# A two-layer diffusion trunk on eight cores: layer 1's mixer starts with its own queries, the last modulation chunk moves into the hole before it, and the loads' homes are handed out in another order

## The chip, the cores and the metric

One Trainium2 chip; the program runs on all 8 of its cores at once. The cores don't exchange data: each runs the same instructions on its own part. Cores 0 to 3 each end with 64 of the 256 latent tokens, cores 4 and 5 with 64 of the 128 context tokens, and cores 6 and 7 repeat cores 0 and 1. The metric is the device time, in microseconds, of the slowest core.

## What is computed

Two layers, each with a mixer and a SwiGLU feed-forward block (FFN), both with a modulated norm ahead of them and a gated residual behind. Layer 0's mixer is a pair of bidirectional recurrences (HGRN2 and mLSTM), layer 1's is windowed attention beside latent attention (MLA).

```python
sh1, sc1, g1, sh2, sc2, g2 = adaln(cond, ada_w[l], ada_b[l])     # silu(cond) @ ada_w + ada_b, 6 chunks of 1024
h = rms_norm(x, norm1_g[l]) * (1.0 + sc1) + sh1
x = x + g1 * mixer(h)
h = rms_norm(x, norm2_g[l]) * (1.0 + sc2) + sh2
x = x + g2 * ((silu(h @ w1) * (h @ w3)) @ w2)
...
qc, kc, vc, cq, ckv, kr = split_cols(h @ w_in_odd)               # layer 1: queries, keys, values, low-rank parts
qm = rms_norm(cq, q_norm_g) @ w_uq ; ckv = rms_norm(ckv, kv_norm_g)
k_nope, v = ckv @ w_uk, ckv @ w_uv                               # then softmax attention, w_out_odd, FFN, final norm
```

## The kernel before

**What a core does.** Layer 0 and the keys and values of layer 1 are computed for all 256 tokens, with tokens along the free axis (X is 128 x 8 x 256). Layer 1's queries, its output projection and its FFN are computed for the core's own 64 tokens only.

**Weights.** About 160 MB are read once. `plan_units` lists them as units of mostly 1 MB, in the order of use, and SyncE (SP, lines 1252 to 1325) issues their loads in just that order, one after the other: at each it waits until the home that the unit gets is free, and whatever stands behind it in the list waits too. Up to layer 1's small matrices the homes are a ring of six buffers `raw` (4 to 10 units are in flight or in use); three units of layer 1 (`in1` 5, 0 and 1, the weights of the queries `cq` and `qc`) go early to buffers far1 to far3. From `out1` on (layer 1's output projection: 4 units, then `up1` 22, `down1` 11) there are 21 homes, dealt out in the order of the list `turn_of`: far0, the homes of `in1` 3, `in1` 2, `uk` and `in1` 4, far1 to far3, four parts of the split buffers, the two of `uq`, and late0 to late6. The late ones lie on tiles of layer 1's mixer; the last four of them are free only when that mixer's last value product is done (`("pv", 7)`).

**Two kinds of matmul.** Weights of a product with 256 tokens are split: ScalarE (ACT, L1372) copies the unit to a rounded high part, GpSimd (POOL, L588) subtracts to get the low part in pieces of 512 columns, of which VectorE (DVE, also L588) takes a share in some units (`vector_share`). The high and low parts are a ring of two (a unit can be split when the unit two places before it has been used). TensorE (PE) then makes three products (L601 to L603). Products with the 64 own tokens, and the modulation, use the weights as loaded (`wide`, L643; `strips`, L726).

**Modulation.** Its 12 chunks of 1024 outputs take four 1 MB units each, 48 in all, numbered n = 0 to 47. 28 are products on PE (`strips`: 16 matmuls and then, for a whole chunk, a copy `take_rows` on DVE, transposes `columns_to` on PE and `biases_to` on DVE). `ADA_PLACES` says where: 8 at the start, 4 between layer 0's first projections ("in0"), 4 in "levels", 8 in "mlstm", 2 and 2 around the norm. The last 20 are made by DVE during FFN 0 (`vada`), from loads that ACT issues into three buffers `vada_raw` (L1420).

**The seam between the layers.** FFN 0's second product runs over m = 0 to 7, each with two units `down0` 2m and 2m+1. ACT splits them ahead (`split_to`), DVE adds the residual and its square (L1933, L1918 to L1928). Then: `stat(2)` on PE (L783) sums the squares; ACT's `norm` makes rstd with Ln and Exp; DVE's `norm` and ACT make the eight tiles of h in turn (L1864, L1402, L1857). Only behind that does DVE cut the own 64 tokens out of X (`queries`, L1911) and make `hq` (`query_norm`). PE goes on with the features `ckv` and `kc` (`first_features`, paced by h), the turned cache, `kr`, `vc`, and then the queries `cq` and `qc` by `wide`, turns, `nope` (the keys from `uk`), scores, values, `out1`. SP's loads of the caches and the second part of the constants (L1258, L1259) stand ahead of `out1` 2 and wait for the last `down0` product.

Of the kernel before, what the change touches and what calls it, by code (L numbers as in the profile page):

```python
# [25 lines left out]
ALU = mybir.AluOpType  # L26
ACT = mybir.ActivationFunctionType
# [116 lines left out]
ADA_PLACES = {"start": 8, "in0": 4, "levels": 4, "mlstm": 8, "mlstm_norm": 2, "norm1": 2, "ffn0": 20}  # L144
# [33 lines left out]
def vector_share(name, i):  # L178

    return 4 if name == "in0" and i < 2 else 2 if (name == "up0" and i >= 2) or (name == "out0" and i == 3) else 1 if name == "down0" else 0  # L180
# [11 lines left out]
def plan_units():  # L192
# [40 lines left out]
    add("in1", 1, DT, 256, 3)  # L233
    add("in1", 1, DT, 256, 2)
# [12 lines left out]
def build(nc, I, O):  # L247
# [8 lines left out]
    with ctx:  # L256
# [8 lines left out]
        def overlay(tensors):  # L265

            with ExitStack() as phase:
# [75 lines left out]
        by_token = of_x[:, FT * TQ:FT * TQ + 512]  # L343
        x_tok, g2_row, y_g, y = (of_hi[:, 512 * i:512 * i + 512] for i in range(4))
# [4 lines left out]
        ada_sum = [[t[:].rearrange("p a b -> p (a b)") for t in (XQ, hq)],  # L349
                   [t[:].rearrange("p a b -> p (a b)") for t in (ht, rstd)]]  # L350
# [116 lines left out]
        signal("roped", "hq_scaled", "hq_ready", "cq_sq", "cq_rstd", "cq_ready", "ckv_t", "ckvhi", "ckv_ready", "cache_ready", "odd_sent",  # L467
# [25 lines left out]
        for u in range(len(units)):  # L493
# [7 lines left out]
            else:  # L501
                first_of_w, first_late = RAW + len(far), RAW + len(far) + len(of_w)
                in_3, in_2, in_4, for_uk, for_uq = (buffer_of[number[name]] for name in (("in1", 3), ("in1", 2), ("in1", 4),
                                                                                 ("uk", 0), ("uq", 0)))
                later = ring_place[split_index[number[("in1", 2)]]]
                turn_of = [RAW, in_3, in_2, for_uk, in_4, *range(RAW + 1, first_of_w), first_of_w + later,
# [25 lines left out]
        first_vada = ada_units("ffn0")[0] // 4  # L532

# [58 lines left out]
        def _(pe):  # L592
# [59 lines left out]
            def back(key, blocks):  # L652

                turn(misc, ("back", key), [(i * P, by_token[0:rows, i * P:(i + 1) * P]) for i, rows in enumerate(blocks)])
# [106 lines left out]
            def modulation(place, first=0, end=None, between=None):  # L761

                for n in ada_units(place)[first:end]:
# [6 lines left out]
                    else:  # L770
                        mm.then_inc(adas.done, 1)
                        release[u] = (adas.done, adas.at[("ada", n // 4)] + 1)
                        columns_to(n // 4)
                    if between is not None:
                        between()
                        between = None

# [303 lines left out]

            stat(2)
            in1 = lambda i: number[("in1", i)]
# [43 lines left out]
            def values(n):  # L1127
# [3 lines left out]
                for k in range(TK // P):  # L1131
                    for x in range(2):
# [6 lines left out]
            first_features([("ckv", 0), ("ckv", 1), ("kc",)], [(in1(3), 0), (in1(3), P), (in1(2), 0)], 24)  # L1139
            pe.wait_ge(S["cache_in"], 16 * 7)  # L1140
            turn(misc, ("cache",), [(0, cin_k[:]), (P, cin_r[:].rearrange("p a b -> p (a b)")),
                                    (2 * P, cin_c[:, 0:P]), (3 * P, cin_c[:, P:2 * P])])
            out = dense.fill(pe, ("kr",))
# [5 lines left out]
            square_sums("ckv_norm", sq, 0)  # L1149
            features(("vc",), in1(2), P)  # L1150
            wide(("cq",), [(half, in1(5 + half), k, 0, (2 - half) * P, hq[:, k, :], 0) for k in range(DT) for half in range(2)],
                 lambda k: pe.wait_ge(S["hq_ready"], k + 1))
            dense.was_read(pe, ("vc",))
            turn(misc, ("v",), [(c * P, rt[:, 0, c * P:(c + 1) * P]) for c in range(NCH)])
# [6 lines left out]
            wide(("qc",), [(half, in1(half), k, 0, 2 * P, hq[:, k, :], 0) for k in range(DT) for half in range(2)])  # L1161
            dense.was_read(pe, ("cq",))
            back("cq", (P, TQ))
# [16 lines left out]
            dense.was_read(pe, ("qc",))  # L1180
            back("qc", (P, P))
            nope(1)
            square_sums("cq_norm", cq_sq, 2)
# [58 lines left out]
        def _(sp):  # L1242
# [11 lines left out]
            for u, (name, i, kt, cols) in enumerate(units):  # L1254
                if (name, i) == ("out1", 2):
# [7 lines left out]
                if last is None:  # L1263
# [4 lines left out]
                    elif u == first_far:  # L1268
                        sp.wait_ge(S["vada_used"], VADA)
# [59 lines left out]
        def _(pool):  # L1329
# [1120 lines left out]
```

## Time and profile before

| | |
|---|---|
| median of 3 timed runs | 658.55 us (657.87 to 673.06) |
| profiled execution, its own time | 662.21 us |
| its span on the slowest core (core 1) | 660.4 us, cores 635.8 to 660.4 us |
| busy on core 1 | PE 583.3, DVE 408.8, ACT 229.6, POOL 251.7 us |
| DMA | 164.02 MB, mean 248 GB/s |
| last `down0` product ends, `pv` 7 frees the last homes, last weights land | at about 495, 575 and 646 us |

How to read it: a span is from the first to the last instruction of a core; the execution's own time is 1.8 us above it. PE is "busy" for as long as a matmul is anywhere in its pipeline, so a stretch that is 4.00 of 4.00 us busy can still be one in which it issues slowly. "DMA share" is the mean busy share of the core's 16 DMA engines.

### The profile page before, as it was taken

What the parts mean: (1) busy time and instruction counts of PE and PEld (TensorE: products, weight loads), DVE (VectorE), ACT (ScalarE), POOL (GpSimd) and SP (SyncE); (2) the same over time, 40 slices, a digit from 0 to 9 for tenths busy, and PEclk for the clock granted to TensorE, in tenths of its full rate; (3) what the DMA queues carried; (4) which work ended last, traced back from release to release, by engine and by line L of the source; (5) the groups of instructions that cost most, each with busy time, mean ns of one, the idle gap of its engine ahead of it and who ended that gap; (6) DMA issues with size and microseconds to landing.
All of it is one profiled execution on the core that took longest, in us unless ns stands there. A gap on an engine that the chain in (4) does not pass through costs nothing.

```text
span 660.4 us, 10980 instructions; the slowest of 8 cores (635.8 to 660.4 us)
## 1 busy us (share of the span) xinstructions
PE 583.3 (88%) x4432; PEld 485.3 (73%) x4432; DVE 408.8 (62%) x668; ACT 229.6 (35%) x381; POOL 251.7 (38%) x188
## 2 busy tenths in 40 slices
PE   1569999699999999989999998999896899989982
PEld 0329888598988769788899997999895766456620
DVE  0547798999930885856998997778448543220001
ACT  0016423431244753253343434333334434310200
POOL 0001857737658033813535434577475200000000
PEclk9857999788888888889999998999897899989997
DMA  7989777375639659979998999998999489999990
GB/s 216 315 276 294 244 242 245 96 241 169 226 129 253 196 176 288 263 211 278 282 287 258 285 284 269 262 297 239 243 249 249 158 252 328 332 309 312 330 334 19
DMA packets 136704, 164.02 MB, mean 248 GB/s; under 512 B 6151, under 2 KB 105294, under 8 KB 136398
## 3 DMA queue, kind: packets, MB, share of 16 engines
q1 hardware_dynamic: 125552, 136.78, 68.9%
q10 hardware_dynamic: 11102, 26.54, 13.6%
q8 instruction: 35, 0.57, 0.3%
q14 instruction: 15, 0.12, 0.1%
HBM read 161.70 MB, written 1.61 MB: 247 GB/s over the span
## 4 chain that ended last, share of the span: by engine, by line
PE 55%; DMA 19%; DVE 10%; POOL 5%; ACT 4%; SPq 3%; issue 2%; DVEq 0%; ACTq 0%; POOLq 0%
PE banks L601 9%; PE banks L643 9%; PE banks L602 8%; PE banks L603 8%; DMA raw<-in_ffn_w 6%; DMA raw<-in_ada_w 6%; POOL w L588 5%; DMA late<-in_ffn_w 3%; PE banks L726 3%; ACT w L1372 3%; SPq L1325 3%; PE banks L909 2%; PE banks L719 2%; PE banks L703 2%; DMA cin_r<-in_cache_mla_krope 2%
## 5 line engine op out<-in xcount | busy, mean ns | idle before, releaser
L588 POOL TENSOR_TENSOR w<-raw,w 128x512 fp32r<-128x512 f32 x167 | 237.2, 1447 | 275.8 <-ACT w L1372 275.8
L601 PE MATMUL banks<-h_hi,w 128*128 128x256 f32 (+1 forms) x600 | 180.2, 300 | 16.7 <-POOL w L588 5.6
L602 PE MATMUL banks<-h_lo,w 128*128 128x256 f32 (+1 forms) x600 | 175.4, 292 | 0.0
L603 PE MATMUL banks<-h_hi,w 128*128 128x256 f32 (+1 forms) x600 | 175.2, 292 | 0.0
L601 PEld LDWEIGHTS banks<-h_hi,w 128*128 128x128 f32 (+1 forms) x600 | 120.9, 201 | 25.9 <-issue 15.4
L1372 ACT ACTIVATE w<-raw 128x2048 fp32r<-128x2048 f32 (+2 forms) x66 | 110.8, 1682 | 77.3 <-PE banks L603 44.1
L602 PEld LDWEIGHTS banks<-h_lo,w 128*128 128x128 f32 (+1 forms) x600 | 121.2, 202 | 0.2
L603 PEld LDWEIGHTS banks<-h_hi,w 128*128 128x128 f32 (+1 forms) x600 | 121.1, 202 | 0.2
L588 DVE TENSOR_TENSOR w<-raw,w 128x512 fp32r<-128x512 f32 (+1 forms) x66 | 82.9, 1289 | 29.0 <-ACT w L1372 28.5
L726 PE MATMUL banks<-raw,cond 128*32 128x256 f32 x448 | 37.8, 468 | 22.7 <-DMA raw<-in_ada_w 22.7
L601 PE MATMUL banks<-u_hi,w 128*128 128x256 f32 x176 | 50.5, 287 | 2.6 <-POOL w L588 2.6
L602 PE MATMUL banks<-u_lo,w 128*128 128x256 f32 x176 | 50.1, 285 | 0.0
L603 PE MATMUL banks<-u_hi,w 128*128 128x256 f32 x176 | 50.1, 285 | 0.0
L726 PEld LDWEIGHTS banks<-raw,cond 128*32 128x32 f32 x448 | 13.5, 125 | 38.1 <-DMA raw<-in_ada_w 18.3
L1961 DVE SCALAR_TENSOR_TENSOR banks<-vada_raw,cond,banks 128x1024 f32<-128x1024 f32 x30 | 38.5, 1284 | 0.5
L601 PEld LDWEIGHTS banks<-u_hi,w 128*128 128x128 f32 x176 | 33.9, 193 | 3.6 <-issue 3.6
L1432 ACT ACTIVATE u_hi<-uf 128x256 fp32r<-128x256 f32 x22 | 9.2, 419 | 74.5 <-DVE uf L1978 74.5
L602 PEld LDWEIGHTS banks<-u_lo,w 128*128 128x128 f32 x176 | 34.0, 193 | 0.0
L603 PEld LDWEIGHTS banks<-u_hi,w 128*128 128x128 f32 x176 | 33.9, 193 | 0.0
L703 PE MATMUL banks<-w,h_hi 128*128 128x512 f32 x64 | 27.0, 422 | 0.0
L705 PE MATMUL banks<-w,h_lo 128*128 128x512 f32 x64 | 26.4, 412 | 0.0
L704 PE MATMUL banks<-w,h_hi 128*128 128x512 f32 x64 | 26.4, 412 | 0.0
(390 smaller groups left out, 891.3 us busy)
## 6 DMA issues: line engine op xcount, KB each, us to landing
raw<-in_ada_w SPq DMA_DIRECT2D x28, 1024.0 KB, 9.7
raw<-in_ffn_w SPq DMA_DIRECT2D x44, 512.0 KB, 10.2
vada_raw<-in_ada_w ACTq DMA_DIRECT2D x20, 1024.0 KB, 10.4
raw<-in_w_in_even SPq DMA_DIRECT2D x18, 1024.0 KB, 9.5
raw<-in_ffn_w SPq DMA_DIRECT2D x16, 704.0 KB, 10.8
raw<-in_ffn_w SPq DMA_DIRECT2D x9, 1024.0 KB, 18.4
late<-in_ffn_w SPq DMA_DIRECT2D x9, 1024.0 KB, 15.5
part<-in_ffn_w SPq DMA_DIRECT2D x8, 1024.0 KB, 18.4
```

Source lines behind the costliest of these rows:

```text
L588: eng.tensor_tensor(low_part(s)[:, at:to], whole_raw(u, at, to), high(s)[:, at:to].bitcast(F32), ALU.subtract).then_inc(S[done], 1)
L601: pe.matmul(out, s_hi, m_hi, start=first and j == 0, stop=False)
L602: pe.matmul(out, s_hi, m_lo, start=False, stop=False)
L603: mm = pe.matmul(out, s_lo, m_hi, start=False, stop=last and j == len(terms) - 1)
L643: mm = pe.matmul(wide_out[0][TQ * half:TQ * half + TQ, to:to + cols], x, w[:, k, at:at + cols], start=n < 2, stop=n >= len(terms) - 2, ski ...
L703: pe.matmul(halves_out[c][:, :], h_hi[:, 4 * i + k, t], w1, start=i == 0 and k == 0, stop=False)
L704: pe.matmul(halves_out[c][:, :], h_hi[:, 4 * i + k, t], w2, start=False, stop=False)
L705: mm = pe.matmul(halves_out[c][:, :], h_lo[:, 4 * i + k, t], w1, start=False, stop=i == 1 and k == 3)
L726: mm = pe.matmul(out[32 * g:32 * g + 32, 0:256], cond[:, 2 * i + k, :], w[:, k, 256 * g:256 * g + 256], start=i == 0 and k == 0, stop=i == ...
L1325: sp.dma_start(to, src).then_inc(raw_in[buffer_of[u]], 16)
L1372: act.activation(high(s)[:, 0:n], whole_raw(u), ACT.Copy)\
L1961: ins = dve.scalar_tensor_tensor(so_far[:, :], w, c, so_far[:, :], ALU.mult, ALU.add)
```

## The change

- **Modulation units.** None is made between layer 0's first projections any more ("in0" 4 to 0), so all later places take chunks that come four units earlier. The last chunk (layer 1's second gate, n = 44 to 47, needed only after the attention) is made on PE in a new place "norm2", beside `stat(2)`: two of its loads go by ACT to `vada_raw` at m = 4 and 5 of FFN 0's second product and are used by `kept_modulation`; two stand in SP's list between `in1` 3 and `in1` 2. Its transposes and biases come later (`columns_to(12)` behind `vc`).
- **Queries first.** DVE cuts X's own tokens out at m = 4 and m = 7, and rstd's right after Exp; `query_norm` makes all of hq before the norm of the 256 tokens. PE's order becomes `cq`, `qc`, `ckv`, turns of both queries, `kc`, cache, sums of squares, `kr`, `vc` and so on; ACT's evacuations follow it (two of them inside its norm).
- **Splitting.** DVE takes two of the four pieces of `in1` 3, ahead of the last residual; POOL waits for the whole norm before its pieces of `in1` 2; ACT splits `in1` 2 and 4 behind rstd, not ahead of `stat(2)`'s Ln.
- **Homes.** `turn_of` begins with far0, the home of the last modulation unit, far1 to far3, and only then those of `in1` 2, `in1` 4 and `uk`. The caches and constants are loaded ahead of `out1` 0, not `out1` 2. `out1` 0 waits for the second kept unit's product instead of for DVE's twentieth.

```diff
-ADA_PLACES = {"start": 8, "in0": 4, "levels": 4, "mlstm": 8, "mlstm_norm": 2, "norm1": 2, "ffn0": 20}
+ADA_PLACES = {"start": 8, "in0": 0, "levels": 4, "mlstm": 8, "mlstm_norm": 2, "norm1": 2, "ffn0": 20, "norm2": 4}
...
-    return 4 if name == "in0" and i < 2 else 2 if (name == "up0" and i >= 2) or ...
+    return 4 if name == "in0" and i < 2 else 2 if (name, i) == ("in1", 3) or (name == "up0" and i >= 2) or ...
...
     add("in1", 1, DT, 256, 3)
+    ada("norm2", 2)
     add("in1", 1, DT, 256, 2)
...
-                turn_of = [RAW, in_3, in_2, for_uk, in_4, *range(RAW + 1, first_of_w), first_of_w + later,
+                last_ada = buffer_of[number[("ada1", 23)]]
+                turn_of = [RAW, last_ada, *range(RAW + 1, first_of_w), in_2, in_4, for_uk, first_of_w + later,
                            first_of_w + SPLIT + later, for_uq, buffer_of[number[("uq", 1)]], first_of_w + 1 - later,
...
+        fetch_at.setdefault(("down", 4), []).append(VADA)
+        fetch_at.setdefault(("down", 5), []).append(VADA + 1)
...
+            kept_modulation(0)
             stat(2)
+            kept_modulation(1)
+            modulation("norm2", 2)
...
-            first_features([("ckv", 0), ("ckv", 1), ("kc",)], [(in1(3), 0), (in1(3), P), (in1(2), 0)], 24)
+            wide(("cq",), ..., lambda k: pe.wait_ge(S["hq_ready"], k + 1))
+            wide(("qc",), ...)
+            first_features([("ckv", 0), ("ckv", 1)], [(in1(3), 0), (in1(3), P)], 24)
+            back("cq", (P, TQ), cq_tok)
+            back("qc", (P, P), qc_tok)
+            features(("kc",), in1(2), 0)
             pe.wait_ge(S["cache_in"], 16 * 7)
...
-                if (name, i) == ("out1", 2):
+                if (name, i) == ("out1", 0):
                     dense.filled(sp, ("down", 0, DT - 1))
...
-                        sp.wait_ge(S["vada_used"], VADA)
+                        sp.wait_ge(S["half_used"], marks[("ada", kept[1])])
...
+                if units[u][:2] == ("in1", 2):
+                    pool.wait_ge(S["h_ready"], 24 + DT)
                 low_pieces(pool, s, 0, shares[s][0], "lo_ready")
...
+                if n == 2:
+                    split_to(split_index[number[("in1", 4)]] + 1)
...
-                split_to(split_index[number[("in1", 4)]] + 1)
...
+                    if m == DT - 1:
+                        low_share("in1", 3)
...
                     residual(("down", l, m), 2 * l + 2, l, m, 5)
+                    if m in (4, DT - 1):
+                        queries((by_half[:, m // 5], X[:, m // 5 * 4:m // 5 * 4 + 4, :]))
...
+            dve.wait_ge(S["rstd_ready"], 3)
+            queries((rstd_q[:, :], rstd[:, 0, :]))
+            query_norm(rstd_q[:, :])
             norm(2, 24, None)
-            queries((by_half[:, 0], X[:, 0:4, :]), (by_half[:, 1], X[:, 4:8, :]), (rstd_q[:, :], rstd[:, 0, :]))
-            query_norm(2, rstd_q[:, :])
+            take_rows(11)
```

## Rows read from the trace of the kernel before

**Rows 1.** Windows: PE, PEld, DVE, ACT, POOL busy (x), clock, DMA share, GB/s.

```profile
430.00:477.00 47.00, 44.72 (x366) 44.54 (x365) 32.13 (x35) 14.69 (x11) 30.59 (x22) 0.96 0.94 260
477.00:521.00 44.00, 35.32 (x259) 32.70 (x259) 27.90 (x61) 18.01 (x27) 24.88 (x18) 0.88 0.94 256
521.00:532.00 11.00, 11.00 (x86) 8.28 (x86) 4.97 (x7) 5.84 (x16) 3.92 (x3) 1.00 0.10 28
532.00:581.00 49.00, 46.10 (x360) 27.14 (x355) 17.95 (x57) 18.84 (x63) 0.00 (x0) 1.00 0.99 320
```

**Rows 2.** Chain that ended last, its pieces in order of time: start, us, what.

```profile
92.63 1.00 PE banks L726 x16
...
464.12 12.03 DMA raw<-in_ffn_w
...
503.64 12.51 DMA cin_r<-in_cache_mla_krope
...
518.09 0.21 PE banks L601
...
522.41 0.12 PE banks L601
...
524.92 3.60 PE banks L643 x24
...
625.26 20.59 DMA late<-in_ffn_w
645.89 2.02 PE banks L643 x8
```

**Rows 3.** Groups of PE's instructions by line, 582 to 648 us; last column idle before.

```profile
L643 PE MATMUL banks<-part,X 128*64 128x512 f32 x32 | 7.6, 597 | 1.5 <-DMA part<-in_ffn_w 1.5
L643 PE MATMUL banks<-late,X 128*64 128x512 f32 x16 | 4.0, 601 | 1.0 <-DMA late<-in_ffn_w 1.0
```

**Rows 4.** SP's own waits, 500 to 531 us: in total, times, longest.

```profile
SPq L1284 <- POOL w L588: 19.5, 2, 18.1
```

**Rows 5.** Windows: both queues load (FFN 0); SP's alone, units with 4 KB rows.

```profile
300.00:320.00 20.00, 17.80 (x141) 16.91 (x141) 16.07 (x18) 6.76 (x9) 8.37 (x6) 1.00 0.99 288
...
630.00:640.00 10.00, 9.02 (x44) 2.94 (x40) 0.00 (x0) 0.00 (x0) 0.00 (x0) 1.00 1.01 369
```

**Rows 6.** Windows of strips' line L726 alone, 60 to 100 us (PE, PEld, clock, DMA).

```profile
60.00:100.00 40.00, 4.28 (x64) 1.67 (x64) 1.00 0.82 257
```

**Rows 7.** Windows, all engines, while DVE prepares layer 0's gates.

```profile
69.40:98.60 29.20, 29.20 (x251) 25.49 (x250) 28.30 (x52) 8.32 (x11) 19.68 (x16) 1.00 0.78 239
```

**Rows 8.** DVE's timeline around 99 us; in brackets its idle time before and who ended it.

```profile
98.60 0.42 DVE L1834 COPY ada_row<-banks 128x256 f32<-128x256 f32 x1
100.29 0.69 DVE L2179 TENSOR_TENSOR Am<-banks,const 128x512 f32<-128x512 f32 x1 [1.26 <-PE banks L909]
```

**Rows 9.** PE's timeline in the seam: first matmul behind each idle stretch.

```profile
502.05 0.55 PE L601 MATMUL banks<-h_hi,w 128*128 128x256 f32 x1 [5.03 <-DVE h_lo L1857]
...
516.20 0.33 PE L719 MATMUL banks<-const,cin_k 128*128 128x128 f32 x1 [2.57 <-DMA cin_r<-in_cache_mla_krope]
```

**Rows 10.** DVE's timeline, down0 shares and norm, with POOL at work and without.

```profile
485.07 0.56 DVE L588 TENSOR_TENSOR w<-raw,w 128x384 fp32r<-128x384 f32 x1 [2.50 <-ACT w L1372]
...
489.04 1.68 DVE L588 TENSOR_TENSOR w<-raw,w 128x384 fp32r<-128x384 f32 x1
495.31 0.48 DVE L1933 SCALAR_TENSOR_TENSOR X<-banks,mod,X 128x256 f32<-128x256 f32 x1 [4.59 <-PE banks L603]
...
498.50 1.89 DVE L1864 SCALAR_TENSOR_TENSOR ht<-X,gain,rstd 128x256 f32<-128x256 f32 x2 [2.16 <-ACT rstd L1390]
```

**Rows 11.** The same for ACT's split of a down0 unit and POOL's pieces of `in1` 3 and 2.

```profile
476.17 1.38 ACT L1372 ACTIVATE w<-raw 128x1408 fp32r<-128x1408 f32 x1 [5.59 <-DMA raw<-in_ffn_w]
...
493.46 6.65 POOL L588 TENSOR_TENSOR w<-raw,w 128x512 fp32r<-128x512 f32 x5 [1.58 <-ACT w L1372]
```

**Rows 12.** SP's timeline, the third of `in1`'s loads to `raw`.

```profile
482.23 2.81 SPq L1323 DMA_DIRECT2D raw<-in_w_in_odd  x1
```

More of the change, by code:

```diff
@@ L178, in vector_share @@
 def vector_share(name, i):
-    return 4 if name == "in0" and i < 2 else 2 if (name == "up0" and i >= 2) or (name == "out0" and i == 3) else 1 if name == "down0" else 0
+    return 4 if name == "in0" and i < 2 else 2 if (name, i) == ("in1", 3) or (name == "up0" and i >= 2) or (name == "out0" and i == 3) else 1 if name == "down0" else 0
 NATIVE = ("ada0", "ada1", "uq", "out1", "up1", "down1")
@@ L343, in build @@
         by_token = of_x[:, FT * TQ:FT * TQ + 512]
+        of_kn = kn[:].rearrange("p j t -> p (j t)")
+        cq_tok, qc_tok, v_features = (of_kn[:, 2 * P * i:2 * P * i + 2 * P] for i in range(3))
         x_tok, g2_row, y_g, y = (of_hi[:, 512 * i:512 * i + 512] for i in range(4))
@@ L532, in build @@
         first_vada = ada_units("ffn0")[0] // 4
+        kept = list(ada_units("norm2"))[:2]
         vada_at = {n: f for f, n in VADA_AT_UP.items()} | {n: FT + m for m, n in VADA_AT_DOWN.items()}
@@ L776, in modulation, with kept_modulation @@
                         between = None
+            def kept_modulation(i):
+                n = kept[i]
+                pe.wait_ge(vada_in[i], 16 * ((VADA + 2 - i) // 3 + 1))
+                mm = strips(ada_bank(n), n % 4, vada_raw[:, i, :].rearrange("p (k n) -> p k n", k=2))
+                mark(mm, ("ada", n))
             def stat(n):
@@ L1148, in _ @@
             release[in1(4)] = (dense.done, dense.at[("kr",)] + 1)
-            square_sums("ckv_norm", sq, 0)
+            square_sums("cq_norm", cq_sq, 2)
             features(("vc",), in1(2), P)
[L1151 to L1154, printed above, removed]
+            columns_to(12)
             pe.wait_ge(S["odd_in"], 16)
@@ L1160, in _ @@
             rotate(("rot", 0), turn_s, kT[:, 0:T], T)
-            wide(("qc",), [(half, in1(half), k, 0, 2 * P, hq[:, k, :], 0) for k in range(DT) for half in range(2)])
-            dense.was_read(pe, ("cq",))
-            back("cq", (P, TQ))
+            dense.was_read(pe, ("vc",))
+            turn(misc, ("v",), [(c * P, v_features[:, c * P:(c + 1) * P]) for c in range(NCH)])
             misc.was_read(pe, ("rep",))
@@ L1383, in evacuate, with norm @@
                 act.activation(dst, src(bk), func, **kw).then_inc(ring.read(key), 1)
-            def norm(n, base):
+            def norm(n, base, between=None):
                 bk = misc.filled(act, ("stat", n))
@@ L1403, in norm @@
                                    bias=mod[:, l, 8 * k + m:8 * k + m + 1]).then_inc(S["hhi_ready"], 1)
+                    if between is not None and m in between:
+                        between[m]()
             def token_rstd(n):
@@ L1656, in _ @@
             ffn(0)
-            norm(2, 24)
             def take(key, dst):
@@ L1701, in _, with take_cq, take_qc @@
             two_blocks = lambda b: b[:, 0:2 * P].rearrange("p (i g t) -> p i g t", i=2, g=2)
+            def take_cq():
+                bk = dense.filled(act, ("cq",))
+                act.activation(cq_tok[:, 0:P], bk[:, 0:P], ACT.Copy)
+                act.activation(cq_tok[0:TQ, P:2 * P], bk[0:TQ, P:2 * P], ACT.Copy).then_inc(dense.read(("cq",)), 1)
+            def take_qc():
+                bk = dense.filled(act, ("qc",))
+                act.activation(qc_tok.rearrange("p (j g e) -> p g j e", j=2, g=2),
+                               bk[:, 0:2 * P].rearrange("p (g j e) -> p g j e", g=2, j=2), ACT.Copy)\
+                    .then_inc(dense.read(("qc",)), 1)
+            norm(2, 24, {3: take_cq, DT - 1: take_qc})
             for k in range(2):
@@ L1706, in _ @@
                 square(sq[:, k, :], ckvf[:, k, :])
+            split_unit("uv", 1)
+            bk = misc.filled(act, ("back", "cq"))
+            act.activation(cqf[:, 0:3:2, :], bk[:, 0:P].rearrange("p (g t) -> p g t", g=2), ACT.Copy)
+            act.activation(cqf[:, 1, :], bk[:, P:P + TQ], ACT.Copy).then_inc(misc.read(("back", "cq")), 1)
+            misc.was_read(act, ("back", "cq"))
+            for k in range(3):
+                square(cq_sq[:, k, :], cqf[:, k, :])
+            evacuate(misc, ("back", "qc"), two_tiles(qc), two_blocks)
             bk = misc.filled(act, ("cache",))
@@ L1719, in _ @@
             act.activation(mask_r[:, 1, :], cst("mla_mask"), ACT.Copy).then_inc(S["masks_ready"], 1)
-            split_unit("uv", 1)
+            take(("kr",), krr[0:32, :])
+            root("cq_norm", 0, 3 * P)
             for k in range(2):
@@ L2352, in _ @@
             gains(3)
+            biases_to(12)
             dve.wait_ge(S["cache_ready"], 1)
```

76 lines of the change are left out of this document (29 added, 47 removed).

## The prediction

> **What bounds the kernel now.** I read the windows first, for the second half of the span, since most of the change lies there. From 430 us on the DMA engines are all but full [rows 1]: share 0.94 up to 521 us, 0.99 from 532 to 581 us. The one hole is 521 to 532 us, with 0.10. The end of the chain of waits says the same [rows 2]: the last weights of `down1`, issued at 625.26 us, land 20.59 us later, at 645.85 us, the last eight matmuls take 2.02 us more, and then comes a fixed tail (sum, norm, output, to 660.4 us) that the change doesn't touch. So the end is set by one stream of loads and by the holes in it. Who makes the hole is told by SP's own waits [rows 4]: 18.1 us in one wait for POOL, at the line where a load waits for a split unit's low parts. That is `out1` 3, which was given the home of `uk` and `uv`; everything behind it in SP's list waits along.
>
> PE is the second limit, and close. Between 582 and 648 us its groups idle for loads only 1.5 and 1.0 us [rows 3]. So if the stream ran faster and PE did not, at most 2.5 us would be won; if layer 1's mixer ends earlier and the stream does not, nothing is won. Both have to move.
>
> In the front I looked at the strips that go away and at the engine beside them. PE's four units of strips between layer 0's first projections take 4.28 us [rows 6], and they stand on the chain that ended last (one of the four pieces in [rows 2]). But DVE, which turns those projections into gates, is busy 28.30 of 29.20 us from 69.4 to 98.6 us [rows 7]: PE's being earlier can't be passed on while DVE has no gap. Only behind it there is one: 0.42 us for the copy of the chunk's rows, then 1.26 us of idle time until PE's first level product [rows 8].
>
> **The change part by part.**
>
> *Front.* Strips gone: 4.28 us of PE, 4 MB of loads. PE reaches the first level product 4.28 us earlier, but that product needs what DVE finishes just before 98.60 us; DVE itself [rows 8] loses the copy (0.42 us) and the idle time (1.26 us). Gain 1.7 us. Bounds: 0, if POOL's pieces, now denser, slow DVE's operations by as much; 4.28 us, if DVE's chain shortens too. I take 1.7, the sum of the two rows. The loads gone from here are worth nothing by themselves: the DMA share is 0.78 in that stretch [rows 7], not full.
>
> *The four loads of the last chunk,* put into the full stretch. A 1 MB load with 4 KB rows took 1.049 MB / 369 GB/s = 2.84 us where such loads stream alone [rows 5], so the four cost the stream 4 x 2.84 = 11.4 us.
> With two queues at work the 16 engines moved 288 GB/s at a share of 0.99, with SP's alone 369 [rows 5]: a second queue adds no speed. The Trainium skill (DMA: Bandwidth & Descriptors, "Issuing engines are not separate DMA queues") says that DMAs begun by different engines interleave on the same 16, and so speaks against the two loads that go by ACT. By that rule they cost the full 5.7 us that I count; were they lanes of their own, the sum would be 5.7 us lower. The rows agree with the rule.
>
> *The holes of the stream.* Free time of the DMA engines from 430 us [rows 1]: 47 x 0.06 + 44 x 0.06 = 5.5 us spread over the crowded part, 11 x 0.90 = 9.9 us in the hole, 49 x 0.01 = 0.5 us behind it. With the new order of homes the hole should close: far1 is free when `cq` is done, far2 and far3 when `qc` is, both now at the mixer's start (by the path below: h's first tile was begun at 498.50 us [rows 10]; 4.3 us of delay and some 2.5 us for hq's own ten operations bring `cq` to 505.3 us, and at 3.60 us each [rows 2] `cq` ends at about 509 us, `qc` at 513 us), while four more loads keep the queue filled until about 520 us; the homes that POOL frees late stand behind them. Of the 5.5 us I count half, 2.7 us (bounds 0 and 5.5), as more is queued. Regained: 9.9 + 0.5 + 2.7 = 13.1 us. Stream: 11.4 - 13.1 = -1.7 us (bounds +1.0 and -4.5).
>
> *PE's path through the seam.* Before, PE idles 5.03 us for the norm and 2.57 us for the caches [rows 9], and runs at the lower of its clock levels behind each (1.2 instead of 2.4 GHz): the same matmul every 0.21 instead of 0.12 us [rows 2], some 40 of them, 40 x 0.09 = 3.6 us. In the new order the strips (4.28 us, taken as in the front) and the queries' `cq` and `qc` fill the norm's hole, so these 11.2 us go. Against that:
> - the strips themselves, 4.3 us;
> - the kept load at m = 4 is in flight with the `down0` unit issued at 464.12 us, which took 12.03 us [rows 2] and on whose landing ACT's split waited (5.59 us of idle time) [rows 11]. It comes up to 2.84 us later, and PE with it (bounds 0, if it finds a gap in the engines, and 2 x 2.84 = 5.7, if the second kept load falls on a waited-for unit as well);
> - DVE's two pieces of `in1` 3 ahead of the last residual run beside POOL's two: 1.68 us a piece, against 0.56 without POOL (for 384 columns) [rows 10]. The split ended at 493.4 us (POOL started at 493.46 [rows 11]), so 2 x 1.68 = 3.4 us end at 496.8, where the residual stood at 495.31 us [rows 10]: 1.5 us (bounds 0 and 3.4);
> - POOL begins `in1` 2 only behind the norm: its four pieces at 6.65 / 5 = 1.33 us [rows 11] take 5.3 us, while `ckv` and the two turns cover about 4. About 1 us is open. The norm itself, no longer beside POOL, runs with some 0.48 us an operation instead of 0.95 to 1.5 [rows 10], but it is now covered by `cq` and `qc`, so I count nothing for it; without that cover it would be 3 us.
> Sum: -11.2 + 4.3 + 2.8 + 1.5 + 1 = -1.6 us for the mixer's end. The splits of `in1` 2 and 4 behind Ln give stat's reader some 0.5 us earlier and ask for a landing that comes later by the loads put ahead of it; as h is covered, I set both at nothing. DVE's cutting of X moves out of the space behind the norm to places where DVE idles (4.59 us before the last residual [rows 10]), also nothing. The caches, moved ahead of `out1` in SP's list, land behind four more loads and two fewer: at about 518 instead of 516.15 us, when PE is just done with `kc`.
>
> *Sum.* Stream -1.7, front -1.7: -3.4 us. PE's path: -1.6 - 1.7 - 2.5 (its slack) = -5.8 us. The stream decides. Span 660.4 - 3.4 = 657.0 us, own time 662.2 - 3.4 = 658.8 us. The profiled execution lies 3.7 us above the median of the runs, so the median comes to 655 us (-0.5%). A measurement of this kernel tells about 2% from no change, 13 us; this is far within.
>
> **The rivals.**
> 1. *The whole gain.* PE's 4.28 us in front pass on, because DVE's operations there run faster as POOL's pieces move away, and the stream fills every gap (-4.5). Together -8.8: 649.8 us. For it: strips of all four units are on the chain that ended last. Against it: DVE's 28.30 of 29.20 us, and units issued in the crowded part wait for homes that PE and POOL free at their own pace.
> 2. *The hole isn't filled* (the slower side). Place: SP behind `uq`, where it now waits for a strip's home, the kept product and then for `cq`. If PE gets to `cq` late, the queue runs dry as before, and the four loads are added to a stream whose hole is only moved: +11.4 - 1.7 = +9.7 us, 668 us. It decides when `cq` ends later than the queued loads reach. Queued then are about 1 + 0.1 + 0.5 + 1 + 1.2 + 1.5 + 2.1 = 7.4 MB behind some 500 us, at 256 GB/s [rows 1] 29 us, so to 529 us. I expect `cq` at 509 us; 20 us of margin speak against it, and a single bad wait on SP, as in [rows 4], for it.
> 3. *The queries don't begin the mixer.* PE's order puts the two listed units of the last chunk ahead of `cq`. If the second lands late, PE stands as it did. It takes the place in SP's list of the third `in1` load (issued at 482.23 us [rows 12], plus 2.8); with the 12.03 us of [rows 2] it lands at 497 us, with the longest, 20.59 us, at 505, and the second kept load adds 2.8. PE wants it at about 502 us. Those 6 us lost eat the 5.8 us that PE's path gains in all: the time stays at 658.5 us, and the reordering doesn't do what it says.
>
> **How the numbers follow.** Forecast 0.62 (own range 650 to 660 us, from the bounds of front and stream), rival 1 0.15, rival 2 0.11, rival 3 0.12. The predicted time is the forecast's, 655 us. The range reaches below rival 1 and up into rival 2: 646 to 666 us. Faster by over 2% means under 645.4 us, which even rival 1 misses by 4 us: 0.07. Slower by over 2% means over 671.7 us, rival 2 with a further loss: 0.04. Within 2%: 0.89.
>
> **What would show it.** Right: no window from 500 to 576 us (less the shift) with a DMA share under 0.9; SP's long wait for POOL gone or at most 5 us; PE's idle time between the last `down0` product and `cq` under 2 us in any one piece; the mixer's last value product 2 to 5 us earlier and the last landing too; DVE's first level operation about 1.7 us earlier, with PE idle ahead of that level product instead. Wrong: a dry stretch of the stream behind the cache loads (rival 2); PE waiting for an `ada_w` load or for hq at the seam (rival 3); DVE's gate stretch shorter than 26 us (rival 1); FFN 0's second product later by much more than 3 us, which would put the kept loads' price higher than I have it.

## The result: slower by 1.3 per cent

After the change the kernel takes 1.0129 times what it took before (95% interval 1.0081 to 1.0176), some 8.5 us more. That is small, but the interval lies clear of 1. The comparison leaves out the executions in which one die ran at a lower clock (with those in, both medians of five are close, 665.49 and 664.76 us), and three of the profiles read further down are of such executions: the first one of "queries first alone", the one with ACT's two loads later, and the one with two loads added to queries first, in which B (defined below) is 71.4 us on the four cores with the highest clock and 71.2 us on all eight. The profiled execution after took 661.61 us, its span is 659.8 us on core 1, the other cores' are 640.7 to 659.4 us.

Single cores differ by 19 us (after) and 25 us (before) in one execution, and their granted clocks differ too. So I read stages: the median, over the eight cores, of how long a stage takes. Times in us:

| kernel | A | B | C | free in C | D | B to D | MB in B to D |
|---|---|---|---|---|---|---|---|
| before | 48.3 | 67.9 | 78.4 | 10.0 | 70.8 | 217.0 | 60.8 |
| after | 51.3 | 74.5 | 75.1 | 0.5 | 72.2 | 222.1 | 65.0 |

A: from layer 0's first projection to its first level product. B: FFN 0's second product (`down0`). C: from its end to the mixer's last value product. D: from there to the last landing of a weight. "Free in C" is the time in C for which the 16 DMA engines carry no packet (their mean), MB is what they carry. Behind D lie 14.5 us in both kernels. A, B and D are longer by 3.0, 6.6 and 1.4 us, C is shorter by 3.3. The sum is +7.7; the ends of the eight cores have moved by 8.0 us (648.1 to 656.1).

**The hole.** Windows of the kernel after, the same four stretches and columns as in [rows 1]:

```profile
430.00:477.00 47.00, 38.06 (x296) 37.12 (x295) 26.52 (x33) 12.32 (x9) 25.91 (x18) 0.89 0.93 241
477.00:521.00 44.00, 41.03 (x369) 35.51 (x368) 22.63 (x47) 20.54 (x44) 20.01 (x15) 1.00 0.99 260
521.00:532.00 11.00, 9.26 (x49) 6.58 (x47) 6.90 (x19) 3.72 (x9) 0.00 (x0) 1.00 1.03 346
532.00:581.00 49.00, 46.22 (x378) 26.22 (x378) 17.56 (x57) 16.65 (x52) 0.00 (x0) 0.97 1.00 312
```

The DMA share (next to last column) of the third stretch has gone from 0.10 to 1.03: the hole is closed, as announced. In the second one PE is busy for 41.03 us at full clock where it was 35.32 us at 0.88. But in the first one, which lies in B in both kernels, PE's work has fallen from 44.72 to 38.06 us and its granted clock from 0.96 to 0.89, while the DMA engines were as full as before. There the time is lost.

**FFN 0's second product.** Waits of engines in B, core 1: first the kernel before (427 to 496 us), then the one after (412 to 489 us; the SP line is 500 to 531 us and answers to [rows 4]). Columns: in total, times, longest.

```profile
PE banks L601 <- POOL w L588: 2.6, 2, 2.3
ACT w L1372 <- DMA raw<-in_ffn_w: 15.6, 4, 5.6
```

```profile
PE banks L608 <- POOL w L595: 8.9, 2, 5.4
ACT w L1394 <- DMA raw<-in_ffn_w: 28.3, 6, 9.4
...
SPq L1345 <- POOL w L595: 5.6, 1, 5.6
```

A `down0` unit goes through a load, ACT's split, POOL's low parts and PE. After the change ACT waits 28.3 instead of 15.6 us for loads, and PE, at the end of that row, 8.9 instead of 2.6. Core 1 shows it more strongly than most: the medians of the eight cores are 21.3 instead of 16.6 us for ACT and 7.6 instead of 3.3 us for PE. The chain that ended last (start, us, what) names the transfers:

```profile
433.07 11.37 DMA raw<-in_ffn_w
...
452.27 15.70 DMA raw<-in_ffn_w
...
486.85 10.63 DMA raw<-in_w_in_odd
...
603.54 17.26 DMA raw<-in_ffn_w
...
623.16 22.13 DMA late<-in_ffn_w
645.34 2.02 PE banks L650 x8
```

The load issued at 452.27 us takes 15.70 us, against 12.03 for the one of [rows 2]; ACT issues the first kept load at 453.97 us, beside it, and the second at 468.00 us, just behind its landing. PE's wait for that unit is 5.38 us. On every core after the change one such wait stands 54 to 59 us into B, 3.4 to 6.1 us long (median 5.3), where before the longest wait in B was 1.3 to 2.9 us (median 1.8). And the clock falls behind it: over the 7 us that follow, the granted clock is 0.57 to 0.78 on all eight cores, part of the time at the lower of the two levels (1.2 instead of 2.4 GHz), where before it was 1.00 on six cores and 0.76 on two. So B's 6.6 us are two things: 4.3 us of longer waits (7.6 - 3.3), and some 2.3 us, the rest, which I put down to the lower clock (0.95 in B instead of 1.00, medians).

**The front.** Timeline of PE, DVE and POOL of the kernel after, ahead of the first level product (start, us; in brackets the idle time before and who ended it):

```profile
86.03 5.57 POOL L595 TENSOR_TENSOR w<-raw,w 128x512 fp32r<-128x512 f32 x5 [0.60 <-ACT w L1394]
97.05 5.16 POOL L595 TENSOR_TENSOR w<-raw,w 128x512 fp32r<-128x512 f32 x4 [5.45 <-ACT w L1394]
...
95.61 0.41 DVE L2113 TENSOR_SCALAR PFSI<-PFSI,oml,lb 128x256 f32<-128x256 f32 x1
96.06 0.29 DVE L2114 TENSOR_SCALAR kb<-PFSI 128x256 f32<-128x256 f32 x1
96.39 0.43 DVE L2117 TENSOR_TENSOR km<-kf,kb 128x256 f32<-128x256 f32 x1
...
97.20 1.35 DVE L2127 TENSOR_TENSOR PFSI<-PFSI 128x128 f32<-128x128 f32 x1
98.59 1.23 DVE L2113 TENSOR_SCALAR PFSI<-PFSI,oml,lb 128x256 f32<-128x256 f32 x1
99.86 1.23 DVE L2114 TENSOR_SCALAR kb<-PFSI 128x256 f32<-128x256 f32 x1
101.13 1.37 DVE L2117 TENSOR_TENSOR km<-kf,kb 128x256 f32<-128x256 f32 x1
...
102.89 0.28 DVE L2127 TENSOR_TENSOR PFSI<-PFSI 128x128 f32<-128x128 f32 x1
...
102.55 3.75 PE L924 MATMUL banks<-q,km 128*128 128x128 f32 x16 [7.58 <-DVE km L2117]
```

And the same units of POOL before:

```profile
87.99 5.79 POOL L588 TENSOR_TENSOR w<-raw,w 128x512 fp32r<-128x512 f32 x5 [1.80 <-ACT w L1372]
101.38 5.92 POOL L588 TENSOR_TENSOR w<-raw,w 128x512 fp32r<-128x512 f32 x4 [7.59 <-ACT w L1372]
```

Without the strips PE is some 4.3 us earlier, and so is POOL's unit behind it (97.05 instead of 101.38 us). That puts it ahead of the end of DVE's gates, not behind. DVE's same operations take 0.41, 0.29 and 0.43 us just ahead of it, and 1.23, 1.23 and 1.37 beside it; the one of line L2127 takes 1.35 us beside it and 0.28 behind it. DVE ends later, and PE's early arrival turns into 7.58 us of idle time.

**The seam.** PE's timeline between the two FFN stages, after, which answers to [rows 9]:

```profile
488.81 1.07 PE L733 MATMUL banks<-vada_raw,cond 128*32 128x256 f32 x16
489.81 0.70 PE L798 MATMUL banks<-sq,const 128*128 128x256 f32 x2
...
491.30 1.07 PE L733 MATMUL banks<-vada_raw,cond 128*32 128x256 f32 x16
492.18 1.91 PE L733 MATMUL banks<-raw,cond 128*32 128x256 f32 x32
495.18 0.62 PE L650 MATMUL banks<-far,hq 128*64 128x256 f32 x2 [1.09 <-DVE hq L1925]
497.52 0.32 PE L650 MATMUL banks<-raw,hq 128*64 128x128 f32 x1 [1.73 <-DMA raw<-in_w_in_odd]
```

The strips stand in the norm's hole; 1.09 and 1.73 us of waiting are left of 5.03, and no wait for the caches.

### The profile page after: what moved, and what is told of

The parts are those of the page before. It is cut to its first block, busy times and chain, and to the rows that moved or that the text cites. A ratio compares the mean times of both kernels' runs of the same rounds, so it can differ in the third digit from the quotient of the medians.

```text
span 659.8 us, 10980 instructions; the slowest of 8 cores (640.7 to 659.8 us)
## 1 busy us (share of the span) xinstructions
PE 566.9 (86%) x4432; PEld 470.0 (71%) x4432; DVE 402.4 (61%) x664; ACT 228.4 (35%) x381; POOL 249.5 (38%) x186
## 4 chain that ended last, share of the span: by engine, by line
PE 48%; DMA 18%; DVE 17%; ACT 6%; POOL 5%; issue 4%; SPq 1%; DVEq 0%; ACTq 0%; POOLq 0%
PE banks L608 9%; PE banks L609 8%; PE banks L610 8%; PE banks L650 7%; DMA raw<-in_ffn_w 7%; POOL w L595 5%; DMA late<-in_ffn_w 3%; DMA raw<-in_ada_w 3%; ACT w L1394 3%; DMA xtok<-in_x 2%; PE banks L726 2%; PE banks L924 2%; DMA raw<-in_w_in_odd 2%; DVE w L595 2%; PE banks L710 1%
## 5 line engine op out<-in xcount | busy, mean ns | idle before, releaser
L608 PE MATMUL banks<-h_hi,w 128*128 128x256 f32 (+1 forms) x600 | 175.2, 292 | 8.2 <-POOL w L595 3.7
L609 PE MATMUL banks<-h_lo,w 128*128 128x256 f32 (+1 forms) x600 | 170.8, 285 | 0.0
L610 PE MATMUL banks<-h_hi,w 128*128 128x256 f32 (+1 forms) x600 | 170.6, 284 | 0.0
L608 PEld LDWEIGHTS banks<-h_hi,w 128*128 128x128 f32 (+1 forms) x600 | 115.3, 192 | 16.8 <-POOL w L595 7.5
L609 PEld LDWEIGHTS banks<-h_lo,w 128*128 128x128 f32 (+1 forms) x600 | 115.5, 193 | 0.2
L610 PEld LDWEIGHTS banks<-h_hi,w 128*128 128x128 f32 (+1 forms) x600 | 115.4, 192 | 0.2
L608 PE MATMUL banks<-u_hi,w 128*128 128x256 f32 x176 | 51.4, 292 | 8.9 <-POOL w L595 8.9
L733 PE MATMUL banks<-raw,cond 128*32 128x256 f32 x416 | 34.0, 457 | 22.7 <-DMA raw<-in_ada_w 22.7
L610 PE MATMUL banks<-u_hi,w 128*128 128x256 f32 x176 | 50.7, 288 | 0.0
L608 PEld LDWEIGHTS banks<-u_hi,w 128*128 128x128 f32 x176 | 34.6, 197 | 10.2 <-issue 10.2
L1459 ACT ACTIVATE u_hi<-uf 128x256 fp32r<-128x256 f32 x22 | 9.2, 418 | 74.7 <-DVE uf L2000 74.7
L610 PEld LDWEIGHTS banks<-u_hi,w 128*128 128x128 f32 x176 | 34.6, 196 | 0.0
L710 PE MATMUL banks<-w,h_hi 128*128 128x512 f32 x64 | 25.6, 400 | 0.0
L2036 DVE TENSOR_TENSOR part<-part,banks 128x256 f32<-128x256 f32 (+1 forms) x6 | 2.4, 399 | 37.2 <-ACT part L1475 33.7
```

The lines of the kernel that those rows point to most:

```text
L608: pe.matmul(out, s_hi, m_hi, start=first and j == 0, stop=False)
L609: pe.matmul(out, s_hi, m_lo, start=False, stop=False)
L610: mm = pe.matmul(out, s_lo, m_hi, start=False, stop=last and j == len(terms) - 1)
L710: pe.matmul(halves_out[c][:, :], h_hi[:, 4 * i + k, t], w1, start=i == 0 and k == 0, stop=False)
L733: mm = pe.matmul(out[32 * g:32 * g + 32, 0:256], cond[:, 2 * i + k, :], w[:, k, 256 * g:256 * g + 256], start=i == 0 and k == 0, stop=i == ...
```

## The experiments

My theory had three parts. (1) Front: the strips had paced POOL; without them one more unit falls beside DVE's gates. (2) The kept loads' bytes delay `down0`, whose loads were already the limit. (3) Queries first is a gain by itself. Rivals: the waits and strips that were added cost the time, not the bytes; the order of homes, not that of the queries, is the gain.

**Queries first alone.** The chunk stays in the front as before; the order of the mixer and of the homes is the new one.

```
-ADA_PLACES = {"start": 8, "in0": 0, "levels": 4, "mlstm": 8, "mlstm_norm": 2, "norm1": 2, "ffn0": 20, "norm2": 4}
+ADA_PLACES = {"start": 8, "in0": 4, "levels": 4, "mlstm": 8, "mlstm_norm": 2, "norm1": 2, "ffn0": 20}
...
-                turn_of = [RAW, last_ada, *range(RAW + 1, first_of_w), in_2, in_4, for_uk, first_of_w + later,
+                turn_of = [RAW, in_3, *range(RAW + 1, first_of_w), in_2, in_4, for_uk, first_of_w + later,
...
-            kept_modulation(0)
             stat(2)
-            kept_modulation(1)
-            modulation("norm2", 2)
```

> The new order of layer 1's mixer, of the homes and of the caches, but all of the modulation where it was before (four units between layer 0's first projections, twenty on DVE, none at the seam). Stretches are medians over the cores. Theory 1 (the move of the last chunk costs, the order gains): from layer 0's first projection to its first level product 48.3 us as before (51.3 in the changed kernel), FFN 0's second product 68 us as before (74.5), from the norm's sum to the last value product 68 to 70 us (77.0 before, 72.8 changed: the strips' 4.3 us go too). The loads then have 11.4 us less to carry than in the changed kernel, so the time falls by 6 to 10 us against before. Rival (the order by itself gains nothing, since the stream of loads is the bound and has its hole whatever PE does): last stretch from the last value product to the last landing longer by what the mixer gains, time within 2 us of before.

> The same kernel as queries_only, for an interval. Its stages from FFN 0's second product to the last landing were 211.2 us against 217.0 before (median of the cores), and nothing ahead of that was changed. Theory (the stream of loads decides): 5 to 6 us faster than before, ratio 0.990 to 0.993. Rival (the gain of that one profile was chance, since a stage's length moves with the granted clock): ratio 0.997 to 1.003.

The first profile gave A 48.3, B 67.2, C 75.0, B to D 211.2 us. An interval came with the second set of runs: 0.9951 of the time before (0.9919 to 0.9983), A 48.3, B 66.9, C 75.0, B to D 211.9. So part 3 holds, but the gain over the kernel before is 3 us: the 6 to 10 us first expected and the 0.990 to 0.993 expected next were too much. From the norm's sum to the last value product it took 72.7 us, not the expected 68 to 70. C is as long without the strips as with them (75.0 and 75.1 us), because without them PE stands still in their place, and its granted clock in C is 0.95 instead of 1.00 (medians):

```profile
485.11 0.66 PE L645 MATMUL banks<-far,hq 128*64 128x256 f32 x1 [3.82 <-DVE hq L1910]
```

The strips as PE's work are thus free in that hole.

**The front, from both sides.** First the changed kernel with four groups of strips put back into their old place, on data that is there anyway, the result unused. No load is added. Then the changed kernel with a wait for POOL and nothing else.

```
-                    modulation("in0", (j - 5) // 2, (j - 3) // 2)
+                    strips(bank[3], (j - 5) // 2, of_x.rearrange("p (k n) -> p k n", k=2))
```

> The changed kernel with sixteen matmuls of the same form as a unit of strips, on data that is there already and with the result unused, put back at the four places between layer 0's first projections: PE's old pace without the four loads. Theory 1 (PE's pace sets the pace of ACT's splits and POOL's pieces, POOL's denser pieces slow DVE's gate chain, and that chain is what the first level product waits for): from the first projection to the first level product 48.3 us, as before, though PE does 4.3 us more than in the changed kernel (51.3). Rival (the changed order of the loads and homes does it): 51 us or more.

```
+                if units[u][:2] == ("in0", 7):
+                    pool.wait_ge(S["level_ready"], 2)
```

> The changed kernel with one wait more: POOL begins the low parts of in0 7 only when DVE has finished the gates. Theory (the strips paced POOL; without them a fourth unit of POOL's pieces falls beside DVE's gates and makes DVE's operations there 1.2 to 1.4 instead of 0.3 to 0.42 us long): from the first layer 0 product to the first level product 48.3 to 49.5 us instead of 51.3; the rest as in the changed kernel (second product of FFN 0 74 to 75 us). Rival (DVE is late for another reason, such as what PE or ACT hands it): 51 us or more.

With more work on PE, A falls from 51.3 to 48.3 us, and POOL's unit is back at 100.91 us:

```profile
100.91 5.92 POOL L595 TENSOR_TENSOR w<-raw,w 128x512 fp32r<-128x512 f32 x4 [7.59 <-ACT w L1394]
```

With POOL held, A is 47.6 us, 3.7 less than after the change and 0.7 less than before. Its timeline (core 2) shows the short operations to the end, and POOL released by DVE:

```profile
95.37 5.08 POOL L595 TENSOR_TENSOR w<-raw,w 128x512 fp32r<-128x512 f32 x4 [7.54 <-DVE Qd L2125]
...
93.75 0.41 DVE L2115 TENSOR_SCALAR PFSI<-PFSI,oml,lb 128x256 f32<-128x256 f32 x1
94.20 0.29 DVE L2116 TENSOR_SCALAR kb<-PFSI 128x256 f32<-128x256 f32 x1
94.53 0.43 DVE L2119 TENSOR_TENSOR km<-kf,kb 128x256 f32<-128x256 f32 x1
```

Part 1 is shown. B stays at 73.6 and 72.7 us in these two, so the front has no share in it. B to D, in which they are the changed kernel, is 218.6 and 217.1 us, against 222.1 in its own profile: so much do single profiles differ, and differences below are given against all three.

**The last chunk's loads, elsewhere.** Once all four in SP's list behind `in1` 3, once ACT's two at the seventh and eighth step of the second product instead of the fifth and sixth.

```
-    ada("norm2", 2)
+    ada("norm2")
...
-        fetch_at.setdefault(("down", 4), []).append(VADA)
-        fetch_at.setdefault(("down", 5), []).append(VADA + 1)
```

> The changed kernel, but all four loads of the last modulation chunk stand in SP's list behind in1 3 and none is issued by ACT during FFN 0's second product. Theory 1 (the two loads that ACT issues are in flight with weights for which PE waits): FFN 0's second product 68 to 69 us on the median core, as before (67.9), against 74.5 in the changed kernel; its m = 5 and 6 take 10.3 and 7.9 us again, not 14.0 and 9.9. The seam then pays: the last strips land later, the queries begin 3 to 6 us later after the norm's sum than in the changed kernel. Rival (it is the other place of the units in the ring of six, or DVE's share of in1 3): the second product stays at 73 us or more.

```
-        fetch_at.setdefault(("down", 4), []).append(VADA)
-        fetch_at.setdefault(("down", 5), []).append(VADA + 1)
+        fetch_at.setdefault(("down", 6), []).append(VADA)
+        fetch_at.setdefault(("down", 7), []).append(VADA + 1)
```

> The changed kernel with ACT's two loads of the last chunk issued at m = 6 and 7 of FFN 0's second product, not at m = 4 and 5. Theory 1: they fall behind the waited-for units, so the second product takes 68 to 70 us (74.5 in the changed kernel), m = 5 back to about 10.3 us; the in1 loads and the strips at the seam are later by up to 5.7 us. Rival (ring place or DVE's share): 73 us or more.

B falls to 68.5 and 67.5 us, and C grows from 75.1 to 83.0 and 81.9. B to D is no shorter than in the changed kernel (222.7 and 222.0 against 217.1 to 222.1 us). What then waits is PE. All four in SP's list, PE's timeline (core 3):

```profile
488.15 1.07 PE L730 MATMUL banks<-raw,cond 128*32 128x256 f32 x16 [0.81 <-DMA raw<-in_ada_w]
490.74 1.07 PE L730 MATMUL banks<-raw,cond 128*32 128x256 f32 x16 [1.52 <-DMA raw<-in_ada_w]
495.51 0.47 PE L647 MATMUL banks<-raw,hq 128*64 128x128 f32 x1 [3.12 <-DMA raw<-in_w_in_odd]
```

ACT's two later, PE's waits from 425 to 515 us (core 4), the first of them at the seam, the second in B:

```profile
PE banks L733 <- DMA vada_raw<-in_ada_w: 5.8, 2, 4.9
PE banks L608 <- POOL w L595: 2.0, 1, 2.0
```

In all three places tried ahead of the mixer the loads' price is paid at that place.

**Bytes or waits?** The changed kernel with all its waits, issues and strips, but 64 of 1024 columns brought by the four loads, then by ACT's two only; the last modulation chunk is computed from what else lies there.

```
+                    part = D if n < VADA else 64
...
-                                  I["ada_w"][p // 6].rearrange("(k p) n -> p k n", p=P)[:, r:r + 2, at:at + D])\
+                                  I["ada_w"][p // 6].rearrange("(k p) n -> p k n", p=P)[:, r:r + 2, at:at + part])\
```

> The changed kernel, but of the last chunk's four loads only 64 of 1024 columns are brought; the strips run on what else lies in the buffers, so the last modulation chunk is not the reference's. All waits, issues and strips stay. Theory (it is the four loads' bytes in a full stream): second product of FFN 0 back from 74.5 to 67 to 68.5 us, from there to the last landing 208 to 212 us instead of 222, busy time of the DMA engines there about 200 instead of 216 us; the front stays slow (51.3 us). Rival (the strips, ACT's issues and the new waits cost it): second product over 72 us, the long stretch over 218 us.

> As small_loads, but only the two loads that ACT issues are cut; the two in SP's list bring all. Theory: second product 67 to 68.5 us, since only ACT's two fall into it; the stretch from its start to the last landing 215 to 217 us, half way. Rival (the second product is slow by the SP list's order too): over 70 us.

And the other side: queries first alone, with ACT's two 1 MB loads added and no strips; before the places are used again SP and ACT wait for the landing (these waits aren't shown).

```
+        fetch_at.setdefault(("down", 4), []).append(VADA)
+        fetch_at.setdefault(("down", 5), []).append(VADA + 1)
```

> The other side of small_kept: the kernel queries_only, to which ACT issues the same two 1 MB loads at the fifth and sixth step of FFN 0's second product, into the same buffers, with no strips; nobody uses the data. Theory: second product from 67 to 73 to 75 us by the loads alone, the stretch from its start to the last landing from 211.5 to 217 to 219 us. Rival (the loads find room, what costs is the strips' place in PE's order): second product under 69.5 us, the stretch under 214 us.

The layer 1 output of this one is another than the reference's; only stages are read.

| kernel | A | B | C | free in C | D | B to D | MB in B to D |
|---|---|---|---|---|---|---|---|
| all four small | 51.4 | 68.5 | 74.0 | 4.6 | 69.1 | 212.3 | 61.2 |
| ACT's two small | 51.4 | 68.1 | 74.5 | 1.2 | 70.5 | 213.5 | 62.9 |
| queries first + two loads | 48.3 | 71.2 | 74.7 | 7.4 | 69.3 | 215.5 | 62.5 |

It is the bytes: with small loads B is back, the longest of PE's waits in B is 1.9 and 2.0 us (medians) instead of 5.3, and the granted clock in B is 0.99 again. PE's wait for low parts in B (8.9 us after, core 1) is one of 2.0 us, as this row of "ACT's two small" (core 1) shows:

```profile
PE banks L608 <- POOL w L595: 2.0, 1, 2.0
```

Two things came out otherwise than expected. ACT's two carry most of the price in B to D (3.6 to 8.6 of 4.8 to 9.8 us), not half: SP's two add 1.2 us; they go into time that was free (4.6 us free in C without them, 1.2 with). And two loads added to queries first cost B 4.3 us and B to D 3.6, between the two expectations; with them alone B is 71.2 us, where the changed kernel has 72.7 to 74.5. PE's longest wait in B (4.8 us, median) and the clock (0.95) are there nearly as in the changed kernel; what makes the rest wasn't separated.

**Is the hole worth anything?** Queries first with before's order of homes and before's place of the cache loads; and queries first with the product by `uq` moved ahead in PE's order, so that its homes come free sooner.

```
-                turn_of = [RAW, in_3, *range(RAW + 1, first_of_w), in_2, in_4, for_uk, first_of_w + later,
+                turn_of = [RAW, in_3, in_2, for_uk, in_4, *range(RAW + 1, first_of_w), first_of_w + later,
...
-                if (name, i) == ("out1", 0):
+                if (name, i) == ("out1", 2):
```

> queries_only with before's order of homes and before's place of the cache loads. Theory (the new order is what fills the hole): the hole of the stream comes back, free time of the DMA engines from FFN 0's second product to the last landing from 11.8 to about 15 us, and that stretch from 211.2 to 214 to 217 us. Rival (queries first is the whole gain, by PE's path): within 1.5 us of 211.2.

```
             nope(2)
+            wide(("uq",), [(half, number[("uq", half)], k, 0, 3 * P, cqf[:, k, :], 0) for k in range(3) for half in range(2)],
+                 lambda k: pe.wait_ge(S["cq_ready"], k + 1))
             misc.was_read(pe, ("back", "qc"))
...
             scores(1)
-            wide(("uq",), [(half, number[("uq", half)], k, 0, 3 * P, cqf[:, k, :], 0) for k in range(3) for half in range(2)],
-                 lambda k: pe.wait_ge(S["cq_ready"], k + 1))
```

> queries_only with the product by uq moved ahead in PE's order, behind the third of the four products by uk, so that uq's two homes come free some 5 us earlier; SP waited 8.1 us for the first of them. Theory (stream decides): that wait falls to under 4 us, the stretch from FFN 0's second product to the last landing from 211.2 to 207 to 209 us. Rival (PE's order is as tight as the stream): PE waits for the normed cq there, the stretch from the first query matmul to the last value product grows from 68.5 us by 2 or more, and nothing is won.

| kernel | A | B | C | free in C | D | B to D |
|---|---|---|---|---|---|---|
| queries first (second profile) | 48.3 | 66.9 | 75.0 | 7.2 | 69.9 | 211.9 |
| with before's order of homes | 48.3 | 67.6 | 74.6 | 5.8 | 70.2 | 212.5 |
| with `uq` ahead | 48.3 | 66.0 | 75.3 | 9.3 | 68.9 | 210.3 |

With the old order SP's long wait for POOL is back (core 5):

```profile
SPq L1330 <- POOL w L590: 12.4, 1, 12.4
```

and the stretch is as long (212.5 against 211.9 us, one profile each): here the rival was right, the new order of homes is worth nothing that shows. (The hole itself did not grow, as the theory wanted; 5.8 us are free in C against 7.2.) With `uq` ahead SP's longest wait for a product by loaded weights (L645) fell from 8.4 to 6.5 us, not to under 4, but SP then waited 14.7 instead of 10.0 us for the product by `uv`; that kernel has the most free time of the three and the shortest stretch (210.3 us; 207 to 209 were expected). Its ratio to before is 0.9939 (0.9902 to 0.9976), not to be told from 0.9951.

## Why the prediction was wrong, step by step

The forecast was 655.0 us, 0.5% faster; the kernel became 1.3% slower.

1. **Front: -1.7, measured +3.0.** The mechanism was in the text (POOL's denser pieces slow DVE), and the step that failed is its bound, "0, if ... by as much". Four of DVE's operations fell beside the four of POOL that moved ahead: 1.35 - 0.28, 1.23 - 0.41, 1.23 - 0.29 and 1.37 - 0.43 make 3.8 us, and POOL held back gives 3.7 us in return. I had read DVE's row alone [rows 7] and not asked where POOL's unit would then stand, though it began only 2.8 us behind the gates' end.
2. **The kept load at `down0`: +2.8 (0 to 5.7), measured +6.6 in B (4.8 to 6.6 over three profiles).** The place and the way were right: one waited-for unit lands later, and PE with it. Two things were mis-sized. The wait itself became 5.3 instead of 1.8 us (median), 3.5 more, and PE's waits in B 4.3 us more in all; the share was 0.94 already [rows 1] and ACT was waiting for loads [rows 11], so the loads found no gap. And the clock's price behind a wait, which the sum has at the seam, is put at nothing here; the granted clock in B fell from 1.00 to 0.95, and the remaining 2.3 us go with it. Two loads added by themselves make +4.3 us. The Trainium skill (DMA: Bandwidth & Descriptors, "Issuing engines are not separate DMA queues") says that loads begun by different engines run on the same 16 and interleave; these 4.3 us, for loads that ACT issues beside SP's, agree.
3. **A load's size: 2.84 us, measured some 3.5, as an average.** From B to D the DMA engines carry 60.8 MB in 217.0 - 15.7 = 201.3 us before and 65.0 MB in 222.1 - 6.1 = 216.0 us after (15.7 and 6.1 are the free time in all three stages), 3.3 us per MB over loads of all shapes; at that price such a load, 1.049 MB, costs 3.5 us. I took the rate of a stretch in which loads with 4 KB rows run alone. (In B, on cores 1 and 3 of both kernels, packets of 512 bytes, `down0`'s rows, took 3.7 to 3.9 us per MB and those of 4 KB 2.9 to 3.7. So the 288 GB/s of two queues against 369 of one [rows 5] is in part a matter of shapes, which my reading of those rows left out.)
4. **The holes: -13.1 as a gain, measured none.** The hole did close. But "the end is set by one stream of loads and by the holes in it" was the wrong reading of [rows 1, 2, 4]: the stream sets the time in B and in D, not in C. In every profile, of before, after and all the runs, 13 of FFN 1's 33 weight loads are issued ahead of the last value product's end and 20 behind it, the first of them as it ends: the homes hold no more. So D starts with PE, and what a filled hole can give is only what is still in flight at that moment. That was 3.9 us before (median of the cores, to the landing of the thirteenth), not 13.1. It is 4.6 us after, although the hole is closed, for the chunk's loads stand in it: with all four small it is 0.2, with queries first alone 0.6, with `uq` ahead nothing. D takes 68.9 to 72.2 us in all of them: 68.9 to 70.0 in the five profiles in which at most 0.7 us is in flight, 70.8 to 72.2 in the three with 3.9 us or more. This reading rests on these counts and on that order; no run closes the hole and leaves all else as it is.
5. **PE's path through the seam: right in way and nearly in size.** The forecast without the kept load was -4.4 us (-11.2 + 4.3 + 1.5 + 1), measured -3.3 in C. PE's waiting between `stat` and the last value product fell from 7.8 to 3.6 us (median, pieces over 0.3 us) and not to nothing: 1.09 us for hq and 1.73 us for a load stand in the rows above. The lower clock went, as forecast [rows 1: 0.88, now 1.00; in C 0.95 and 1.00, medians]. The terms for DVE's share of `in1` 3 (1.5 us) and POOL's late start (1 us) weren't measured by themselves.
6. **The signs.** No window of low share, SP's wait at 5.6 us (at most 5 was announced), no PE idle time over 2 us at the seam: nearly all as announced for "right". (The 1.09 us for hq is, small, what was listed for rival 3.) They showed that the edits did what they say, not that this was worth time. The two signs that bear on time, the mixer's last value product (558.8 to 568.4 us, median) and DVE's first level operation, went the other way, and the second product's "much more than 3 us" was the one listed as a wrong sign.

Of the rivals, the second (668 us) had the size, but not the cause: its hole was filled. The range is said to reach up into that rival, but it ends at 666 us, below it; 1.0129 times the 658.55 us before are 667.0 us.

## What to carry to other kernels

Price a load by the stage into which it goes: where PE already waits for loads, two more cost 4.3 us here although a second engine issued them, and a gap in the transfers later on doesn't pay that back if it only says that the buffers are full. To a wait that grows add the lower clock behind it. Before an engine is relieved of work in front of a tightly packed neighbour, ask which third engine that work had been pacing. And list, beside the signs that an edit works, one that only a shorter time can give.

## What the hardware showed that I had not expected

Beside POOL's 128x512 subtractions (5.16 us for four, 1.29 each) four of DVE's operations take about the length of one of POOL's each, whatever their own: 0.28 to 0.43 us become 1.23 to 1.37. The Trainium skill (SBUF — State Buffer, "SBUF: two separate sides") has an operation of VectorE that runs in a 2-port mode or has two SBUF inputs, and one of GpSimd that reads SBUF, take one shared pair of ports as an exclusive lock for a whole instruction; that one DVE operation ends per POOL operation in these rows agrees with it.
